# A decoder layer on eight cores: residuals of the last stage summed by TensorE, and low parts moved from GpSimd to VectorE

## What was changed

The residuals of the tail's two norms are put into the PSUM bank of the product by TensorE: eight matmuls of a turned tile with a scaled unit matrix (`eye`, made by GpSimd) open the bank, so that the statistics read PSUM at once. The second norm's sum is taken at twice its size, with four times the epsilon. The last residual is turned back by eight transposes ahead of the last two gate units. The broadcast rows and `res` go. The tile of the first residual is copied as columns, one 128 x 128 piece at a time, in the norm after the first mixer, in place of one copy of rows. Of the nine low parts on GpSimd two stay; VectorE makes the others. The raw ring has 20 slots in place of 16, of which two of the added kind are still filled early.

```diff
     def low(self, eng, n):
         eng.wait_ge(self.high_ready, n + 1)
+        if n < KT:
+            eng.tensor_copy(self.K.own_h[:, n * OWN:(n + 1) * OWN], self.y[:, n % 4, 0:OWN])
...
     def gpsimd(self, pool):
-        pool.wait_ge(self.xn_ready, 1)
-        pool.tensor_copy(self.K.own_xn[:, :], self.K.acc[:, 0, :])
...
-                    for v in range(first_more, first_more + MORE_SLOTS // 2):
+                    for v in range(first_more, first_more + MORE_FIRST):
                         tail_load(sp, K, v)
...
-MORE_SLOTS = KT - SLOTS
+MORE_SLOTS, MORE_FIRST = 2 * (KT - SLOTS), 2
 RING = LENT_SLOTS + RAW_SLOTS + MORE_SLOTS + TT - LENT_SLOTS
...
-GPSIMD_LO = (1, 8, 9, 20, 22, 24, 27, TAIL_UNITS - KT, TAIL_UNITS - KT + 1)
+GPSIMD_LO = (1, 8)
...
-    NORMED, IN, TURN, OUT, GATE = (4, 5, 6, 7), (0, 1), (2, 3), (6, 7), (2, 3)
+    NORMED, IN, TURN, OUT, GATE = ((4, 5, 6, 7), (4, 5, 0, 1)), (0, 1), (2, 3), (6, 7), (2, 3)
+    FINAL = OUT
...
-        MERGE_SPLITS = SPLIT_SLOTS + 2
+        MERGE_SPLITS = SPLIT_SLOTS + 1
...
# GpSimd
-            for n, src in enumerate((K.own_xn, xn, xn)):
-                pool.wait_ge(K.rows_loaded[n], 16)
-                if n:
-                    for h in range(2):
-                        pool.wait_ge(xn_ready[h], 2 * n)
-                    pool.wait_ge(added, 2 * n)
-                step(pool.tensor_tensor(res[:, :], src[:, :], K.rows[:, n % ROW_SLOTS, 0, :], ALU.mult))
-                step(pool.tensor_tensor(res[:, :], res[:, :], K.rows[:, n % ROW_SLOTS, 1, :], ALU.add))
-                if n < 2:
-                    step(pool.tensor_scalar(res[:, :], res[:, :], ALPHA, None, ALU.mult))
-                pool.sem_inc(res_ready, 1)
-                for u in (GPSIMD_LO[3:-2], GPSIMD_LO[-2:], ())[n]:
-                    split(u)
+            for n, scale in enumerate((ALPHA, 2 * ALPHA)):
+                pool.tensor_scalar(eye[:, n, :], ident[:, :], scale, None, ALU.mult).then_inc(eye_ready, 1)
+            for u in GPSIMD_LO[1:]:
+                split(u)
...
# VectorE, norm
-                dve.wait_ge(res_ready, n + 1)
                 for h in range(2):
                     summed(dve, n + 1, h)
-                    dve.scalar_tensor_tensor(acc[:, half(h)], ps[banks[h]][:, :], factor, res[:, half(h)], ALU.mult, ALU.add)\
-                       .then_inc(added, 1)
-                    dve.wait_ge(added, 2 * n + h + 1)
-                    ins = dve.bn_stats(stats[:, h, :], acc[:, half(h)])
+                    ins = dve.bn_stats(stats[:, h, :], ps[banks[h]][:, :])
...
-            norm(1, OUT, 0.5, [LATE_SPLITS + 2])
+            for u in range(LATE_SPLITS, LATE_SPLITS + 2):
+                split(u)
+            norm(1, OUT, [LATE_SPLITS + 2])
             for u in range(LATE_SPLITS + 3, TAIL_UNITS):
                 split(u)
-            dve.wait_ge(res_ready, 3)
+            dve.wait_ge(final_turned, 1)
...
-                dve.tensor_tensor(m[:, half(h)], gate[:, half(h)], res[:, half(h)], ALU.add).then_inc(final, 1)
+                dve.tensor_tensor(m[:, half(h)], gate[:, half(h)], ps[FINAL[h]][:, :], ALU.add).then_inc(final, 1)
...
# TensorE
+            def residual(n, own, banks):
+                pe.wait_ge(eye_ready, n + 1)
+                for k in range(KT):
+                    pe.matmul(ps[banks[k // 4]][:, k % 4 * P:(k % 4 + 1) * P], own(k), eye[:, n, :], start=(k % 4 == 0), stop=False)
...
             turn(MERGED[1], m, 4, 4, turned)
+            residual(0, lambda k: K.own_h[:, k * OWN:(k + 1) * OWN], MIX)
             by_unit("mix", rows_of, MIX, range(KT - 2), KT, M_PARTS, 4)
...
+                    if (s, x) == (0, 0):
+                        residual(1, lambda k: y[:, k, :], OUT)
                     pe.wait_ge(gT_ready, s + 1)
...
             by_unit("gate", rows_of, GATE, range(KT - 2), KT, T_parts(1), 2)
+            pe.wait_ge(y_ready, KT)
+            for k in range(KT):
+                ins = pe.transpose(ps[FINAL[k // 4]][:, k % 4 * P:(k % 4 + 1) * P], y[:, k, :], ident[:, :])
+            ins.then_inc(final_turned, 1)
             by_half("gate", GATE, KT - 2, T_parts(1), 2)
```

More of the change, by code:

```diff
@@ L1770, in _ @@
                 tail_load(sp, K, u)
-            for u in range(first_more + MORE_SLOTS // 2, first_more + MORE_SLOTS):
+            for u in range(first_more + MORE_FIRST, first_more + MORE_SLOTS):
                 tail_load(sp, K, u)
@@ L2099 @@
 UNITS = TAIL_BASE + TAIL_UNITS
-MORE_SLOTS = KT - SLOTS
+MORE_SLOTS, MORE_FIRST = 2 * (KT - SLOTS), 2
 RING = LENT_SLOTS + RAW_SLOTS + MORE_SLOTS + TT - LENT_SLOTS
-ROW_SLOTS = 2
 SPLIT_SLOTS = 2 * SLOTS
@@ L2118, in tail_raw @@
     if slot < MORE_SLOTS:
-        return K.more_raw[:, slot, :]
+        return K.more_raw[slot // SLOTS][:, slot % SLOTS, :]
     return K.acc[:, LENT_SLOTS + slot - MORE_SLOTS, :]
@@ L2147, in tail_load @@
     sp.dma_start(tail_raw(K, u), K.W.dram[TAIL_BASE + u, :, :]).then_inc(K.ring_ready[u % RING], 16)
-def load_ln_rows(sp, K, n):
-    sp.dma_start(K.rows[:, n % ROW_SLOTS, :, :], K.ln_rows_dram[:, n].broadcast_to([P, 2, DM])).then_inc(K.rows_loaded[n], 16)
 def tail_block(nc, K, out):
@@ L2178, in tail_block @@
         cols = sb("cols", [P, 3, 2, KT])
-        res, acc, xn = sb("res", [P, DM]), sb("acc", [P, DM]), sb("xn", [P, DM])
+        xn, eye = sb("xn", [P, DM]), sb("eye", [P, 2, P])
         silu, g = sb("silu", [P, 2, FFN_COLS]), sb("g", [P, 2, FFN_COLS])
@@ L2184, in tail_block @@
         stats, mean_var = sb("stats", [P, 2, 6]), sb("mean_var", [P, 2])
-        std, rstd, shift, eps = sb("std", [P, 1]), sb("rstd", [P, 1]), sb("shift", [P, 1]), sb("eps", [P, 1])
+        std, rstd, shift, eps = sb("std", [P, 1]), sb("rstd", [P, 1]), sb("shift", [P, 1]), sb("eps", [P, 2])
         scratch = sb("scratch", [P, 1])
@@ L2190, in tail_block @@
         weigh, merged, pT_high, pT_ready = sem("weigh"), sem("merged"), sem("pT_high"), sem("pT_ready")
-        res_ready, res_part, eps_ready = sem("res_ready"), sem("res_part"), sem("eps_ready")
+        eye_ready, eps_ready = sem("eye_ready"), sem("eps_ready")
         sums = sem("sums")
-        added, stat, var_ready, std_ready, scale_ready = sem("added"), Step(sem("stat")), sem("var_ready"), sem("std_ready"), sem("scale_ready")
+        stat, var_ready, std_ready, scale_ready = Step(sem("stat")), sem("var_ready"), sem("std_ready"), sem("scale_ready")
         xn_ready, xn_turned = [sem(f"xn_ready{h}") for h in range(2)], sem("xn_turned")
@@ L2198, in tail_block @@
         gate_sig, gated, final, stored = sem("gate_sig"), sem("gated"), sem("final"), sem("stored")
+        final_turned = sem("final_turned")
         block = ctx.enter_context(nc.Block())
@@ L2241, in _ @@
                 load(u)
[L2242 to L2249, removed]
             for h in range(2):
@@ L2299, in split, with norm @@
                     tail_split_hi(act, K, u, w_hi[u % SPLIT_SLOTS])
-            def norm(n):
+            def norm(n, banks):
                 act.wait_ge(var_ready, n + 1)
-                act.activation(std[:, :], mean_var[:, 1:2], ACT.Sqrt, bias=eps[:, :]).then_inc(std_ready, 1)
+                act.activation(std[:, :], mean_var[:, 1:2], ACT.Sqrt, bias=eps[:, n:n + 1]).then_inc(std_ready, 1)
                 act.wait_ge(scale_ready, n + 1)
                 for x in (2, 3):
-                    act.activation(xn[:, quarter(x)], acc[:, quarter(x)], ACT.Identity, bias=shift[:, :], scale=rstd[:, :]).then_inc(xn_ready[1], 1)
+                    act.activation(xn[:, quarter(x)], ps[banks[1]][:, quarter(x - 2)], ACT.Identity, bias=shift[:, :], scale=rstd[:, :]).then_inc(xn_ready[1], 1)
                 for x in range(4):
@@ L2310, in norm @@
                     for k in (2 * x, 2 * x + 1):
-                        ins = act.activation(T_hi[:, k, :], ps[NORMED[x]][:, k % 2 * P:(k % 2 + 1) * P], ACT.Identity,
+                        ins = act.activation(T_hi[:, k, :], ps[NORMED[n][x]][:, k % 2 * P:(k % 2 + 1) * P], ACT.Identity,
                                              bias=cols[:, n + 1, 1, k:k + 1], scale=cols[:, n + 1, 0, k:k + 1])
@@ L2339, in _ @@
                 split(u)
-            norm(0)
+            norm(0, MIX)
             for u in range(AT["mix", KT - 2] + SPLIT_SLOTS, FIRST_SPLITS):
@@ L2345, in _ @@
                 act.activation(embed[:, half(h)], ps[EMBED[h]][:, :], ACT.Copy).then_inc(embed_free, 1)
-            act.activation(scratch[:, :], eps[:, :], ACT.Silu)
+            act.activation(scratch[:, :], eps[:, 0:1], ACT.Silu)
             for what, x in mixer_splits():
@@ L2364, in _ @@
                 split(u)
-            act.activation(scratch[:, :], eps[:, :], ACT.Sqrt)
-            norm(1)
+            act.activation(scratch[:, :], eps[:, 0:1], ACT.Sqrt)
+            norm(1, OUT)
             for u in range(LATE_SPLITS + 3, TAIL_UNITS):
                 split(u)
-            act.activation(scratch[:, :], eps[:, :], ACT.Sigmoid)
+            act.activation(scratch[:, :], eps[:, 0:1], ACT.Sigmoid)
```

(57 more changed lines are left out.)

## What the kernel has to compute

```python
for i in range(DEPTH):        # DEPTH = 1, ALPHA = 2 ** 0.25
    h = _layer_norm(ALPHA * h + 0.5 * _swiglu(h, ffn1_w_in[i], ffn1_w_out[i]), ln1_g[i], ln1_b[i])
    mix = _token_mix(h, positions, w_mix_in[i], lower_bounds[i], hgrn_norm_g[i],
                     w_proj_attn[i], w_proj_hgrn[i], w_mix_out[i])
    h = _layer_norm(ALPHA * h + mix, ln2_g[i], ln2_b[i])
    h = _layer_norm(ALPHA * h + 0.5 * _swiglu(h, ffn2_w_in[i], ffn2_w_out[i]), ln3_g[i], ln3_b[i])
    h = h + jax.nn.sigmoid(h @ ple_w_gate[i]) * (p[i] @ ple_w_proj[i])
# widths: D_MODEL 1024, D_FF 2816, SEQ 1024, p 256 wide; all float32
```

## Baseline

| | |
|---|---|
| median time | 1414.93 us (lowest 1413.48) |
| profiled execution | 1415.38 us; its slowest core spans 1413.6 us, the others 1403.9 to 1408.3 |
| TensorE / VectorE / ScalarE / GpSimd busy over the span | 95% / 53% / 41% / 32% |
| the tail | from about 1237 us to the end |
| busy in 1252 to 1275 us of it | TensorE 16.94, VectorE 22.28, GpSimd 17.20 of 23 us |

### Its profile

The page is one execution under the profiler, slowest core; times in us unless marked ns, Lnnn a source line. Parts: engine busy times, 40 slices in busy tenths (PEclk is TensorE's granted clock), DMA queues, the critical chain, the costliest instruction groups (busy, mean ns, idle before and its releaser), DMA issues. The chain is left out here.

```text
span 1413.6 us, 17421 instructions; the slowest of 8 cores (1403.9 to 1413.6 us)
## 1 busy us (share of the span) xinstructions
PE 1348.8 (95%) x6618; PEld 1115.0 (79%) x6618; DVE 753.6 (53%) x959; ACT 580.0 (41%) x865; POOL 456.8 (32%) x313
## 2 busy tenths in 40 slices
PE   6899999999999999988988999999999999977996
PEld 5688888888888888877866998988788888855885
DVE  6854445444444544656584324325443542388996
ACT  4433333333333333465573323225432121366874
POOL 4575665555663600001037323231132000043014
PEclk8899999999999999999999999999999999999999
DMA  5232222223326755766884213204311111397993
GB/s 180 66 99 89 90 90 78 70 77 90 90 90 176 209 144 142 198 184 185 251 253 148 76 45 120 75 31 149 111 45 45 60 55 57 137 322 256 338 325 121
DMA packets 62802, 189.75 MB, mean 134 GB/s; under 512 B 8064, under 2 KB 14080, under 8 KB 62208
## 3 DMA queue, kind: packets, MB, share of 16 engines
q1 hardware_dynamic: 62576, 184.45, 41.9%
q10 hardware_dynamic: 144, 4.19, 1.0%
HBM read 176.56 MB, written 12.06 MB: 133 GB/s over the span
## 5 line engine op out<-in xcount | busy, mean ns | idle before, releaser
L117 DVE TENSOR_TENSOR w_lo<-w_raw,w_hi 128x1024 fp32r<-128x1024 f32 x154 | 196.2, 1281 | 196.0 <-ACT w_hi L112 97.6
L1144 PE MATMUL bank<-hT_hi,w_hi 128*128 128x512 f32 (+2 forms) x576 | 212.5, 369 | 2.7 <-PEq L347 2.0
L1144 PE MATMUL bank<-hT_lo,w_hi 128*128 128x512 f32 (+2 forms) x576 | 210.2, 365 | 0.0
L1144 PE MATMUL bank<-hT_hi,w_lo 128*128 128x512 f32 (+2 forms) x576 | 209.4, 364 | 0.0
L134 PE MATMUL bank<-w_hi,hT_hi 128*128 128x512 f32 x352 | 139.6, 397 | 8.6 <-DVE hT_lo L827 4.7
L135 PE MATMUL bank<-w_lo,hT_hi 128*128 128x512 f32 x352 | 138.5, 394 | 0.0
L136 PE MATMUL bank<-w_hi,hT_lo 128*128 128x512 f32 x352 | 138.4, 393 | 0.0
L112 ACT ACTIVATE w_hi<-w_raw 128x1024 fp32r<-128x1024 f32 x87 | 91.5, 1056 | 87.5 <-DMA w_raw<-in_units 75.7
L1144 PEld LDWEIGHTS bank<-hT_hi,w_hi 128*128 128x128 f32 x576 | 109.3, 190 | 22.9 <-issue 7.9
L1144 PEld LDWEIGHTS bank<-hT_hi,w_lo 128*128 128x128 f32 x576 | 109.2, 190 | 15.0
L1144 PEld LDWEIGHTS bank<-hT_lo,w_hi 128*128 128x128 f32 x576 | 109.3, 190 | 13.9
(11 more groups left out here) (321 smaller groups left out, 2931.0 us busy)
## 6 DMA issues: line engine op xcount, KB each, us to landing
w_raw<-in_units SPq DMA_DIRECT2D x222, 512.0 KB, 5.1
acc<-in_units SPq DMA_DIRECT2D x44, 512.0 KB, 11.8
more_raw<-in_units SPq DMA_DIRECT2D x24, 512.0 KB, 11.1
g_rows<-ffn_tiles SPq DMA_DIRECT2D x44, 256.0 KB, 4.5
ffn_lo_raw<-g_rows SPq DMA_DIRECT2D x22, 256.0 KB, 4.4
ffn_lo_raw<-g_rows SPq DMA_DIRECT2D x44, 128.0 KB, 4.2
acc<-in_x ACTq DMA_DIRECT2D x1, 4096.0 KB, 16.9
rows<-in_ln_rows SPq DMA_DIRECT2D x3, 1024.0 KB, 19.4
```

What stands on the lines that cost most here:

```text
L117: dve.tensor_tensor(self.lo[:, ring_slot(u), :], self.raw[:, u % RAW_SLOTS, :], self.hi[:, ring_slot(u), :].bitcast(F32), ALU.subtract).th ...
L1144: ins = pe.matmul(out, (s_hi, s_hi, s_lo)[x % 3], (m_hi, m_lo, m_hi)[x % 3], start=p.opens and x == 0, stop=p.closes and x == n - 1)
```

## Timing with the edit

The kernel now needs 0.5% less time.

| | before | after |
|---|---|---|
| median time of five executions, us | 1414.45 | 1407.24 |
| ratio to before (95% interval) | 1 | 0.995 (0.9933 to 0.9967) |
| profiled execution: its time, slowest core's span, us | 1415.38, 1413.6 | 1405.04, 1403.2 |
| median span of the eight cores, us | 1407.5 | 1400.8 |

The change made the kernel about 7 us faster, 12 were forecast. The busy shares of the page tell little of that: TensorE 96%, VectorE 53%, GpSimd 30%. The place shows when the tail is cut at instructions that both kernels have. The table gives the time between starts of these instructions, each the median of the eight cores' values in one profile.

The account below looks back on a forecast made before the run. The prediction took the 175 us tail to be bound by TensorE waiting for low parts from VectorE, itself slowed mostly by GpSimd. Gains of 14.4 us less 2.5 us of costs gave about 12 us: 1402.5 us, range 1397 to 1410.

Parts of the forecast that it names:

- the removed rows and four more slots: Start of the tail: rows no longer loaded and four added ring slots should keep transfers from limiting the faster start; no size.
- TensorE's waits for low parts of weights: Tail: of 12.8 us that TensorE waits for low parts made by VectorE, about 7 us come back.
- the merge addition: VectorE's addition at the merge, 2.62 us beside a GpSimd split and 0.69 without: 1.9 us gained on the path.
- the extra splits: Up to seven more splits of 1.22 us on VectorE, two behind the first norm, leave some wait after each norm.
- The way to the other side: Second mixer: VectorE, 3 us to spare in 68, falls behind through the moved splits; ends near 1420 us.
- the first norm 2.5 us: At the first norm the residual addition goes and VectorE no longer arrives late: about 2.5 us gained.
- the turned low parts: Tail: about 1 of the 1.9 us that TensorE waits for turned low parts is gained.
- the other waits before the last gated product: Tail, up to the last gated product: about 2 us gained from TensorE's remaining waits.
- three added stretches of TensorE: Residuals in the tail: three stretches of eight small matmuls cost 3.4 us less what is hidden, say 2.5 us.
- the copies in the norm after the first mixer: Copies after the first norm cost about nothing.

## Review

### Why the direction was right and the sum too large

The main cause of the gain: VectorE no longer waits for GpSimd. With GpSimd doing the removed residual arithmetic again on tiles that nobody reads, and the seven moved low parts too, the stretch from the merge (the gated sum of the two mixing branches) to the first norm's statistics went from 18.0 us back to 26.1 (27.2 in the kernel before), and the kernel took 1.0035 of the time before, though TensorE still made the residuals. So of the 9.2 us gained there, 8.1 are lost again with GpSimd's work alone. One at a time, the chain cost 2.5 us there and the low parts 1.3. That is no test of how the two add up, since the chain alone ran beside the merge and not, as with both, behind it. With both, the trace shows the steps: the splits beside the chain took 3.1 us longer, VectorE was late by that, GpSimd's next pair of low parts started first, and the three splits beside it took 7.88 us in place of 3.48.

The main cause of the shortfall: the longer ring. It let six weight units of 512 KB go into the queue of transfers ahead of two small loads, the embedding input and the gain columns (the norms' gains and biases, 24 KB), where two units stood before. ScalarE, which works in order, waited for the columns 6.9 us in the median of the cores in place of 1.3 (8.1 in place of 3.0 on the slowest cores), and TensorE stood 7.2 us for the low part that hangs on ScalarE's next split. With four of the loads put back behind the columns the kernel took 0.9888 of the time before, and 0.995 without that; the stretch from the start of the tail to the merge was 6.8 us shorter (12.4 us after 19.2). With a ring of 16 slots it took 0.9911, with the same stretches in the trace. The intervals of these ratios (0.983 to 0.9947 and 0.9867 to 0.9954) overlap that of the change (0.9933 to 0.9967), so it is the traces, where this stretch is shorter on every core, that settle it.

Point by point:

- The step that failed is the sentence that the removed rows and four more slots "should keep transfers from limiting the faster start". In the kernel before TensorE's list of waits names no transfer, and with 16 slots the second mixer took no longer (83.1 us after 84.0), so the slots had nothing to gain. The rows were no help either: their load stood behind the columns in the queue (issued at 1246.26 us, the columns at 1241.08). The forecast had no term for the order of the queue, though ScalarE's wait for the columns, 3.0 us, stood in the trace before. Up to the merge this cost 6.4 us, more than the gap between the forecast 12 us and the measured 7. With the order put back the whole tail was 13.4 us shorter than before (157.1 after 170.5, medians of the cores).
- The forecast took TensorE's waits for low parts of weights, 12.8 us, as VectorE's lateness and expected about 7 back. About 2 of them stood behind the columns and grew to 7.2. The others fell from 10.8 to 3.5 us: 7.3 back, so for them the step was right, and so was its ground, the slowed additions: the merge addition went from 2.62 to 0.69 us, three splits from 7.89 to 3.48. For the merge addition itself 1.9 us were forecast; TensorE's wait for it was only 1.2 us. It went, but 0.9 of it is there again with the order of the loads put back.
- It said that the extra splits would leave some wait after each norm. They did (2.0 us after the first, 0.6 after the second). The way to the other side, that VectorE with 3 of 68 us to spare falls behind in the mixer, did not come about: that stretch went from 84.9 to 84.0 us. (Its own terms, four splits of 1.22 and 3.4 us, would have ended nearer 1423 than the 1420 us it gave.)
- It gave the first norm 2.5 us. Mean and variance came 3.9 us sooner after the last mix matmul (1.2 us after its start in place of 5.1), but the next stretch became 1.6 us longer: TensorE was still in eleven matmuls without new data, which stand there to keep it busy, when the normed tile was ready. With six of them the stretch fell from 14.8 to 13.3 us.
- About 1 us was expected from the turned low parts and about 2 from the other waits before the last gated product. TensorE's wait for the first went from 1.9 to 1.0 us, and for the low parts of gated products from 2.8 to 0.9.
- It took three added stretches of TensorE at the price of eight turns, 1.14 us each, 2.5 us in sum after some hiding. They took 1.70, 1.70 and 0.79 us from the first of their matmuls to the next other one, 4.2 in all: a residual's matmuls are sixteen in the trace, not eight. This term was too small by 1.7 us.
- It put the copies in the norm after the first mixer at about nothing. No run tests this; the tail began no later than before (1235.6 us after 1236.6).

The Trainium skill, in "SBUF — State Buffer" (SBUF: two separate sides), says that VectorE and GpSimd have one port pair in common, taken whole for an instruction by whichever starts first, and that a VectorE instruction with at most one input in SBUF, outside the modes that use two ports, does not contend with GpSimd (Who interferes with whom). The runs agree: with the chain put back on GpSimd an addition with both inputs in SBUF took 2.56 us where it takes 0.69 alone, and the product with one input in PSUM kept its 0.68.

The Trainium skill, in "DMA: Bandwidth & Descriptors" (Queues, rings and completion order), says that the sync engine has one ring on each of the 16 transfer engines, and that each of these takes up the descriptors of a ring in order. The traces agree: on the slowest cores the columns landed 14.5 us after issue with six units just ahead of them, and with two 9.4 us in the kernel before and 7.0 with the order put back.

### What to carry to other kernels

When ring slots are added, look at what the earlier loads will stand ahead of in the same queue: a small transfer that an in-order engine waits for belongs in front of loads that are needed later. Work on GpSimd is not free because GpSimd is idle: beside VectorE additions with both operands in SBUF it costs the one that starts second, and a first delay can decide who starts second next (the three splits took 3.49 us where VectorE began first and 7.88 where GpSimd did). When a chain becomes shorter, look again at work that was put there to fill its time (eleven matmuls against six: 1.5 us of that stretch). And before a matmul is priced by another, count how many the trace shows for it.

### What was not expected of the hardware

After the idle 7.2 us TensorE's granted clock was 0.50 of full speed, that is 1.2 GHz of 2.4, as this row shows (window, length, busy us of PE, PEld, DVE, ACT, POOL, granted clock, DMA share, GB/s):

```profile
1255.50:1260.70 5.20, 5.20 (x12) 3.84 (x13) 3.62 (x5) 5.19 (x6) 2.96 (x2) 0.50 1.01 359
```

Twelve matmuls took 5.20 us there, where at full clock, at 0.23 us from start to start, they take about 2.8. So the late columns cost more than the wait itself. In the kernel before, eight matmuls ran at this lower clock behind a wait of 2.0 us and three more matmuls, so only four of the twelve are the change's: some 0.8 us by estimate (four times 0.43 less 0.23), which is what the stretch from the embedding input to the merge grew by (5.7 us after 4.9).
